# A hybrid decoder layer on one core: exponentials behind the last z unit, the next steps of the recurrence later, and one weight split on another engine

### What does this kernel compute?

```python
def token_mixer(x, mem, w_in, ...):
    proj = x @ w_in
    qkv, a, bt, z, xc, gb, gc, qm, gl = jnp.split(proj, split_idx, axis=-1)
    qkv = jax.nn.silu(causal_depthwise_conv(qkv, conv_qkv))
    q = l2_normalize(heads(q)) * (GDN_HEAD_DIM ** -0.5)
    k = l2_normalize(heads(k))
    g = -(jnp.exp(a_log) * jax.nn.softplus(a + dt_bias))
    o = gated_delta_rule_chunked(q, k, v, g, beta)     # uses exp(cumsum(g)) and its differences
    y_a = rms_normalize(o) * gdn_norm * silu(z)
    y_b = gb * causal_depthwise_conv(gc * xc, conv_mix)
    y_m = softmax(qm @ km.T) @ vm
    merged = sum of sigmoid(gate) * (y @ w_br) over the three branches
    return merged @ w_o

h = layer_norm(x)
h = layer_norm(ALPHA * h + token_mixer(h))
h = layer_norm(ALPHA * h + moe_ffn(h))       # top 4 of 32 experts, 12.6 MB of weights each
```

### What does the change do?

The step `decay` leaves its exponentials to a new entry of the list, in two parts: the first behind the unit z3, the second (`decayT`) behind xc0. The norms step moves from behind z2 to behind xc0, the lengths from behind z3 to behind xc1, the scores from behind xc1 to behind xc2; the token transposes stay behind xc3, and all later steps stay where they were. The norms matmuls wait for the first part alone. Of the output projection's pieces, number 77 (`4 * N_MIX - 7`, its second) is split on GpSimd in the order of the list, where VectorE split it behind the last sum; and the first four blocks of that projection go through both pieces for the first half of the tokens before the second half.

```diff
@@ mixer_schedule
     for unit in long:
         order += [unit]
-        if unit not in (("xc", 0), ("xc", 2)):
+        if unit == ("z", 3):
+            order += [("exponents", 0)]
+        if unit == ("xc", 0):
+            order += [("exponents", 1)]
+        if unit[0] != "z":
             order += [("g", g.pop(0))]
@@ splits
-        BEHIND_SUMS = 4 * N_MIX - 7
+        LO_ENGINE[4 * N_MIX - 7] = "pool"
@@ act_gdn
-            if name == "decay":
+            if name == "exponents 0":
                 act.wait_ge(g_dve, GD["decay"])
                 for n in range(2):
                     a.activation(expg[:, H * n:H * n + H, :].rearrange("p a b -> p (a b)"), ps[4 + n][:, :], ACT.Exp)
                 a.activation(bexp, gcum, ACT.Exp).then_inc(g_act, 1)
                 a.activation(kend_s, kend_s, ACT.Exp).then_inc(g_act, 1)
+            elif name == "exponents 1":
                 a.activation(decayT, decayT, ACT.Exp).then_inc(g_act, 1)
@@ pe_gdn
             elif name == "norms":
                 pe.wait_ge(g_dve_sq, 1)
                 pe.wait_ge(g_dve, GD["decay"])
-                pe.wait_ge(g_act, GA["decay"])
+                pe.wait_ge(g_act, GA["decay"] - 1)
@@ ScalarE's walk of the list
+                elif kind == "exponents":
+                    act_gdn(act, f"exponents {s[1]}")
@@ project_rows
                 order = [(j, t) for j in range(4) for t in range(NT)]
+                if sums:
+                    order = [(j, t) for t in range(NT) for j in (0, 1)] + order[4:]
@@ VectorE's walk of the list
                 if kind == "prep":
-                    if s[1] != BEHIND_SUMS:
-                        prep_lo(v, d, s[1], "dve")
+                    prep_lo(v, d, s[1], "dve")
@@ VectorE, the sums
-                    if c == KD - 1:
-                        prep_lo(v, d, BEHIND_SUMS, "dve")
```

More of the change, by code:

```diff
@@ L167 @@
 NOT_UNITS = ("decay functions", "g", "prep", "ln", "ya", "sum hi", "sum", "soft", "log decay", "cols", "ab split",
-             "km", "km copy", "hT", "ln stats", "ln root", "router row", "logit rows", "tokens")
+             "km", "km copy", "hT", "ln stats", "ln root", "router row", "logit rows", "tokens", "exponents")
 UNITS = [s for s in SCHEDULE if s[0] not in NOT_UNITS]
@@ L1799, in _ @@
                     continue
-                if kind == "tokens":
+                if kind in ("tokens", "exponents"):
                     continue
```

### What did one profiled run look like?

The page is one execution under the profiler, slowest core; times in us unless marked ns, Lnnn a source line. Parts: engine busy times, 40 slices in busy tenths (PEclk is TensorE's granted clock), DMA queues, the critical chain, the costliest instruction groups (busy, mean ns, idle before and its releaser), DMA issues.

```text
span 1244.6 us, 17191 instructions
## 1 busy us (share of the span) xinstructions
PE 1212.9 (97%) x7101; PEld 608.4 (49%) x7101; DVE 391.1 (31%) x781; ACT 252.4 (20%) x420; POOL 149.5 (12%) x107
## 2 busy tenths in 40 slices
PE   9999999999999999999999999999999999999997
PEld 8999999998633333333333333333333333333332
DVE  5575633335622222222222222222222222222223
ACT  5764354444500000000000000000000000000001
POOL 6454323555100000000000000000000000000000
PEclk9999999999899999999999999999999999999999
DMA  9544232879699999999999999999999999999995
GB/s 333 211 155 151 73 133 68 336 291 341 276 419 426 427 429 429 429 430 428 428 427 430 428 430 430 428 428 427 429 429 428 428 428 428 428 427 427 427 423 235
DMA packets 54253, 453.45 MB, mean 364 GB/s; under 512 B 7022, under 2 KB 7099, under 8 KB 29371
## 3 DMA queue, kind: packets, MB, share of 16 engines
q1 hardware_dynamic: 54202, 452.71, 87.7%
HBM read 451.64 MB, written 1.05 MB: 364 GB/s over the span
## 4 chain that ended last, share of the span: by engine, by line
PE 77%; SPq 9%; DMA 6%; DVE 3%; ACT 3%; issue 1%; POOL 0%; ACTq 0%; DVEq 0%
PE bank L1521 29%; PE bank L1623 14%; PE bank L1288 6%; SPq L832 5%; PE bank L1289 5%; PE bank L1290 5%; DMA late<-in_w_gate_up_dram 4%; PE bank L1485 4%; PE bank L1645 4%; PE bank L1500 2%; DMA late<-in_w_down_dram 2%; PE bank L1606 1%; SPq L841 1%; ACT late L1247 1%; ACT w_hi L1134 1%
## 5 line engine op out<-in xcount | busy, mean ns | idle before, releaser
L1521 PE MATMUL bank<-late 128*64 128x512 f32 x1536 | 343.3, 595 | 4.2 <-DMA late<-in_w_gate_up_dram 4.2
L1623 PE MATMUL bank<-late 128*64 128x512 f32 x1024 | 227.4, 596 | 6.8 <-ACT late L1247 6.0
L1521 PEld LDWEIGHTS bank<-late 128*64 128x64 f32 x1536 | 106.6, 137 | 221.3 <-issue 210.7
L1623 PEld LDWEIGHTS bank<-late 128*64 128x64 f32 x1024 | 70.4, 137 | 140.2 <-issue 125.7
L1288 PE MATMUL bank<-act_hi,w_hi 128*128 128x256 f32 x448 | 129.4, 289 | 2.1 <-DVE early L1875 1.7
L1289 PE MATMUL bank<-act_lo,w_hi 128*128 128x256 f32 x448 | 125.8, 281 | 0.0
L1290 PE MATMUL bank<-act_hi,w_lo 128*128 128x256 f32 x448 | 125.7, 281 | 0.0
L1998 DVE TENSOR_SCALAR late<-bank 128x512 f32<-128x512 f32 x32 | 22.1, 692 | 306.3 <-PE bank L1521 306.3
L1521 PE MATMUL bank<-raw,late 128*64 128x512 f32 x512 | 116.7, 598 | 1.2 <-DMA raw<-in_w_gate_up_dram 1.2
L795 POOL TENSOR_TENSOR w_lo<-raw,w_hi 128x1024 fp32r<-128x1024 f32 x33 | 82.0, 2485 | 98.4 <-ACT w_hi L1134 98.3
L1288 PEld LDWEIGHTS bank<-act_hi,w_hi 128*128 128x128 f32 x448 | 84.4, 188 | 4.3 <-DVE early L1875 2.3
(11 more groups left out here) (341 smaller groups left out, 1193.8 us busy)
## 6 DMA issues: line engine op xcount, KB each, us to landing
late<-in_w_gate_up_dram SPq DMA_DIRECT2D x94, 2048.0 KB, 34.6
late<-in_w_down_dram SPq DMA_DIRECT2D x62, 2048.0 KB, 33.9
raw<-in_w_gate_up_dram SPq DMA_DIRECT2D x32, 2048.0 KB, 33.5
raw<-in_w_in_dram SPq DMA_DIRECT2D x8, 2048.0 KB, 8.4
early<-in_w_in_dram SPq DMA_DIRECT2D x6, 2048.0 KB, 8.3
raw<-in_w_br_dram SPq DMA_DIRECT2D x3, 2048.0 KB, 7.7
raw<-in_w_mem_kv_dram SPq DMA_DIRECT2D x8, 512.0 KB, 11.5
late<-in_w_down_dram SPq DMA_DIRECT2D x4, 1024.0 KB, 24.7
```

The source lines that it names most:

```text
L1521: ins = mm(bk[64 * c:64 * c + 64, :], x_slotT[:, k % 4, 64 * (k // 4):64 * (k // 4) + 64], w[:, kk, at + 512 * c:at + 512 * (c + 1)], star ...
L1623: ins = mm(ps[3][64 * c:64 * c + 64, :], hidT[:, kk, 64 * q:64 * q + 64], w[:, kk, c * 512:(c + 1) * 512], start=(q == 0 and kk == 0), sto ...
```

### How fast was the old version?

| what | value |
|---|---|
| median of 3 runs | 1243.2 us (1242.49 to 1246.15) |
| profiled execution, its time / its span | 1246.32 us / 1244.6 us |
| TensorE busy | 1212.9 us (97%) |
| VectorE / ScalarE / GpSimd busy | 391.1 / 252.4 / 149.5 us |
| DMA busy, 400 to 1200 us | whole, 427 to 428 GB/s |
| granted TensorE clock, mean | 0.995 |

### What happened to the run time?

Run time stayed within half a per cent, up by 0.3%.

The changed kernel takes 1247.27 us at the median (1246.78 to 1248.59), the kernel before 1243.2 us: the ratio is 1.003, 95% interval 1.0023 to 1.0038. It is slower by 4.1 us.

What follows compares the result with a forecast made beforehand. The prediction took the end to hang on the mixer's TensorE time, with DMA busy throughout from 400 us. New waits of 1.5 and 3.0 us less removed gaps of 2.8 gave +1.7 us, 1244.9 us, range 1241.5 to 1247.8.

Steps and rivals of the forecast that it cites:

- What bounds the stage: Mixer, first 337 us: whatever it gains or loses on TensorE should reach the end nearly one to one.
- The gap at the last conv unit, 1.07 us, goes: Last conv unit: its 1.07 us wait for a bank, behind ScalarE's exponentials and two table loads, was to vanish.
- The gap in the output projection, 1.69 us, goes: Output projection: its 1.69 us wait was to vanish, GpSimd ending the split near 295.5, needed at 296.1.
- The norms, now one unit behind z3, wait 1.5 us for the exponentials: Norms matmuls behind z3: ScalarE's 4.3 us chain against one 2.85 us unit was to stall them about 1.5 us.
- The token transposes, one unit behind the scores instead of two, wait 3.0 us: Token transposes behind xc3: with one unit covering VectorE's score work, a wait of about 2.8 us, 3.0 if a split intervenes.
- After that the steps stand behind the same units as before: Recurrence steps after the token transposes: they keep the same units ahead of them; no term in the sum.

### Why was the prediction near the time, and which terms it missed?

The main cause of the slowdown: the token transposes of TensorE wait until VectorE is done with the scores, since they overwrite their banks. The change left one projection unit (2.85 us) instead of two between the scores and these transposes, while VectorE's work on the scores took 5.56 us before and 7.4 us now. TensorE stood idle for 4.75 us, and its clock fell, for another 1.9 us net up to lx0, the next step of the recurrence. With the transposes one unit later and one weight split moved off GpSimd, the wait was gone and the kernel took 1241.15 us instead of 1247.27. Of the whole change only the output projection's part gained: alone it took 1240.45 us against 1242.62, and even with the wait gone the moved steps added nothing to that.

The forecast was 1244.9 us, a loss of 1.7 us, with a range up to 1247.8; measured was 1247.27, a loss of 4.1 us, close to the upper end. The direction held, and so did every wait and gap that was named. Two costs had no term in the sum: VectorE's work growing longer where it was moved to, and the lower clock. Together they are 3.6 us (1.75 us of wait above the forecast's 3.0, and 1.86 us), more than the whole forecast loss, and only the width of the range took them in. "Within 0.3%" had been given 0.73; the ratio came out at 1.003, on the bound (4.07 of 1243.2 us is 0.33%).

- **What bounds the stage.** It was said that what TensorE gains or loses in the mixer reaches the end one to one. In the traces of both kernels and of the six variants the time from the first expert matmul to the end is 906.3 to 907.3 us. This held.
- **The gap at the last conv unit, 1.07 us, goes.** In the changed kernel that wait, for ScalarE's copies, is no longer there, and no table load of ScalarE stands ahead of them.
- **The gap in the output projection, 1.69 us, goes.** It went, and the projection became 2.15 us shorter: with this part alone the kernel took 1240.45 us against 1242.62, GpSimd's split ended at 295.34 (said: near 295.5) and the projection needed it at 296.04. The term was 0.4 us too small.
- **The norms, now one unit behind z3, wait 1.5 us for the exponentials.** They wait 1.31 us. ScalarE's chain behind z3 was put at 4.3 us and took about 4.0: z3 ended near 88.5, and the last small exponential at 92.56.
- **The token transposes, one unit behind the scores instead of two, wait 3.0 us.** This step failed by its size: 4.75 us. The missing unit was right: giving the unit back took 2.80 us off the wait. What was missed is that VectorE's work did not keep its length when it moved. Its last pair of operations took 3.17 us instead of 1.29, since GpSimd's split of a weight piece, which stayed behind xc3, now ran at the same time (110.19 to 112.53); of the pair the first took 2.57 us and the second 0.68. With that one split moved to VectorE the pair took 1.29 us and the wait was 2.88 us, within the 2.8 to 3.0 us that the forecast gave. The Trainium skill says in "SBUF — State Buffer", section "Who interferes with whom", that a VectorE instruction with two SBUF inputs contends with a GpSimd instruction that reads SBUF, and that one with at most one SBUF input (outside its two-port modes) does not. The trace agrees: the pair reads two SBUF tensors, and its first operation ended at 113.08, 0.55 us behind the split's end, as if it had waited for it; the pair before it (one input in PSUM), which overlapped the split's first 0.3 us, kept its 1.39 us. The kernel before already shows the same, at the gap in the output projection that the change removed (VectorE, GpSimd):

```profile
L795 DVE TENSOR_TENSOR w_lo<-raw,w_hi x2: 1211/2052/2893, 296.5 to 299.3; 128x1024 fp32r<-128x1024 f32 x2
```

```profile
295.96 2.38 POOL L795 TENSOR_TENSOR w_lo<-raw,w_hi 128x1024 fp32r<-128x1024 f32 x1 [3.59 <-ACT w_hi L1134]
```

  VectorE's first split there took 2.89 us beside GpSimd's, the next 1.21 us alone: the difference, 1.68 us, is as long as the 1.69 us gap. By this reading the overlap with GpSimd, more than the place behind the last sum, made the gap; no run moves GpSimd's split there alone. The code shows one thing more: the pair that grew long (the queries times their exponentials) touches neither the banks nor the keys and values that the transposes need, but the event they wait for is set behind it. Set behind the pair before, which ended at 110.50, it would by estimate have taken about 3.2 us off the wait; that was not run.
- **No term for the clock.** The sum took idle time as the whole cost of a wait. At the end of the 4.75 us the granted clock was 0.50, until 119.5 us: from the start of the transposes to lx0 it took 7.42 us, against 5.56 before, of which 0.79 us was a wait. With 20 matmuls that nobody reads filling the idle stretch, the clock stayed at 1.00, the same stretch took 5.60 us, and the kernel 1244.64 us. The Trainium skill, "TensorE: Matmul & The Clock Gate", section "What's actually happening", names a half-rate state at 1.2 GHz after idling and a full one at 2.4; the trace agrees, with granted clocks of 0.50 and 1.00, though the last part has a fall to 0.50 with TensorE hardly idle.
- **"After that the steps stand behind the same units as before."** This held: from the start of lx0 (114.52 and 121.15) to the output projection (294.59 and 301.25) the delay is the same 6.6 to 6.7 us.

The sum as the traces have it, in the mixer: +1.31 (norms), +4.75 (transposes), +1.86 (lower clock, less the wait of lx0 that it hid), -1.07 (conv unit), -2.15 (output projection) is +4.7 us; the begin of TensorE's transposes behind the output projection moved by 4.53 us (319.35 to 323.88), the medians +4.1 us. The lowest times of the two kernels differ by 4.7 us (1246.78 - 1242.04), as the sum does; that the medians differ by less may come from the late fall of the clock, between 324 and 335 us, that is told in the last part, but that was not tested.

### What carries over to other kernels?

Before moving a step by a unit, lay the helper engine's work beside the units that cover it: here 5.6 us of work stood under 5.7 us of cover, and taking one unit of 2.85 us out of it could only show as a wait. Then look at what the other engines do in the stretch into which the work moves: here a GpSimd operation that reads SBUF made a pair of VectorE operations with two SBUF inputs take 3.17 us instead of 1.29, and the trace of the kernel before had a case of it already. And count a wait of several microseconds on TensorE as possibly more than its length: behind 4.75 us the matmuls ran at half the clock, behind 2.88 us they did not.

### What did the runs show of the hardware that was not expected?

- The length of the idle stretch alone did not decide whether the clock fell: it did behind 1.95 us, in the kernel with one unit more (granted 0.56 and 0.59 in the two stretches of 2 us after), and did not behind 2.88 us, in the kernel with the moved split.
- The clock also fell with TensorE hardly idle: the profiled execution of the kernel before had 0.50 from 325 to 334 us, and TensorE's longest gap in the 5 us ahead of it was 0.34 us, among transposes and 32-column matmuls:

```profile
320.00:325.00 5.00, 4.66 (x42) 4.42 (x40) 4.39 (x18) 4.10 (x6) 0.00 (x0) 0.97 0.97 364
325.00:330.00 5.00, 5.00 (x26) 5.00 (x25) 2.64 (x13) 2.90 (x8) 0.00 (x0) 0.50 1.01 429
```

  From the transposes to the first expert matmul it took 17.96 us there and 14.40 us in the changed kernel, at the full clock: 3.6 us. Five of the eight profiled executions of this study have such a fall between 324 and 335 us, long or short; those of the changed kernel, of the kernel with the projection's part alone and of the kernel with 20 filler matmuls have none. What brings it was not tested.
- A table load of ScalarE cost 1.3 us in all (89.98 to 91.28, the exponential starting right behind it). The change has two loads fewer between 70 and 97 us, and the gap of TensorE that went with them was 1.07 us.
- A matmul of 128x128 in float32 with the identity takes 0.22 us, two records of 0.11 us in the trace (40 matmuls: 80 records, 8.9 us); whoever counts one record to a matmul puts in twice the time that was meant.
